# Seven block products for a down projection: the second block's down tiles by Strassen's scheme

**Profiler page.** How to read it: one execution, slowest core, us unless ns; L and a number is a source line. 1 busy time by engine, 2 the same in 40 slices (tenths; PEclk the granted TensorE clock), 3 DMA queues, 4 the chain that set the end, 5 groups by cost and what they waited for, 6 DMA issues and landing times.

```text
span 1018.8 us, 14751 instructions
## 1 busy us (share of the span) xinstructions
PE 1010.3 (99%) x5688; PEld 851.1 (84%) x5688; DVE 758.5 (74%) x1208; ACT 556.8 (55%) x848; POOL 232.6 (23%) x322
## 2 busy tenths in 40 slices
PE   9999999999999999999999999999999999999997
PEld 6877788888888877788888888998888888888886
DVE  6997568788777887578787778888865457766665
ACT  6575566545556466656554556845544455334433
POOL 0572600000000272800000004019947620000000
PEclk9999999999999999999999999999999999999999
DMA  9641545555554351365554544553445556564541
GB/s 362 232 159 59 176 155 207 190 182 207 194 180 173 114 218 42 125 221 193 212 195 177 207 168 163 171 201 119 170 150 184 204 186 227 191 214 174 182 149 41
DMA packets 27894, 180.24 MB, mean 177 GB/s; under 512 B 3120, under 2 KB 3248, under 8 KB 7472
## 3 DMA queue, kind: packets, MB, share of 16 engines
q1 hardware_dynamic: 27824, 179.30, 49.5%
HBM read 178.24 MB, written 1.05 MB: 176 GB/s over the span
## 4 chain that ended last, share of the span: by engine, by line
PE 97%; DVE 1%; ACT 1%; DMA 0%; issue 0%; SPq 0%; DVEq 0%
PE pb L747 17%; PE pb L752 10%; PE pb L609 9%; PE pb L610 9%; PE pb L612 8%; PE pb L772 6%; PE pb L771 6%; PE pb L773 6%; PE pb L754 3%; PE pb L1017 2%; PE pb L970 2%; PE pb L673 1%; PE pb L672 1%; PE pb L674 1%; PE pb L709 1%; PE pb L985 1%
## 5 line engine op out<-in xcount | busy, mean ns | idle before, releaser
L1895 DVE TENSOR_TENSOR wlo<-raw,whi 128x2048 fp32r<-128x2048 f32 (+1 forms) x125 | 282.8, 2265 | 102.4 <-ACT whi L1374 102.2
L1374 ACT ACTIVATE whi<-raw 128x2048 fp32r<-128x2048 f32 x159 | 298.5, 1881 | 60.5 <-PE pb L612 34.6
L2772 POOL TENSOR_TENSOR wlo<-raw,whi 128x256 fp32r<-128x256 f32 x268 | 206.8, 810 | 318.9 <-ACT whi L1374 315.2
L747 PE MATMUL pb<-hb,whi 128*128 128x512 f32 x770 | 183.7, 389 | 0.0
L747 PEld LDWEIGHTS pb<-hb,whi 128*128 128x128 f32 x770 | 144.6, 188 | 30.4
L609 PE MATMUL pb<-whi,hb 128*128 128x512 f32 x336 | 134.2, 399 | 0.1
L610 PE MATMUL pb<-wlo,hb 128*128 128x512 f32 x336 | 130.9, 390 | 0.0
L612 PE MATMUL pb<-whi,hb 128*128 128x512 f32 x320 | 124.9, 390 | 0.0
L752 PEld LDWEIGHTS pb<-hb,wlo 128*128 128x128 f32 x880 | 112.8, 191 | 4.3
L752 PE MATMUL pb<-hb,wlo 128*128 128x256 f32 x880 | 114.2, 283 | 0.0
L772 PE MATMUL pb<-wlo,gh 128*128 128x512 f32 x280 | 109.2, 390 | 0.0
(11 more groups left out here) (404 smaller groups left out, 1558.8 us busy)
## 6 DMA issues: line engine op xcount, KB each, us to landing
raw<-wst SPq DMA_DIRECT2D x159, 1024.0 KB, 4.8
raw<-wst SPq DMA_DIRECT2D x10, 512.0 KB, 4.3
gb<-gains SPq DMA_DIRECT2D x3, 512.0 KB, 6.4
XN<-xt SPq DMA_DIRECT2D x2, 512.0 KB, 5.3
X<-x SPq DMA_DIRECT2D x1, 1024.0 KB, 12.1
out<-X SPq DMA_DIRECT2D x4, 256.0 KB, 2.0
PQ<-prm SPq DMA_DIRECT2D x1, 909.0 KB, 4.5
raw<-wst SPq DMA_DIRECT2D x2, 256.0 KB, 7.3
```

The lines of the kernel that those rows point to most:

```text
L747: e.matmul(b[:, :], wh[:, k, s], hb2[:, k, :, :].rearrange("p i q -> p (i q)"), start=k == 0, stop=False)
L1374: e.activation(whi[:, split_slot(m), 0:w], raw[:, m % RAW, 0:w], ACT.Copy).then_inc(*hi(m))
L1895: e.tensor_tensor(wlo[:, split_slot(m), s], raw[:, m % RAW, s], whi[:, split_slot(m), s].bitcast(F32), ALU.subtract).then_inc(*lo_v(m))
L2772: g = e.tensor_tensor(wlo[:, split_slot(m), s], raw[:, m % RAW, s], whi[:, split_slot(m), s].bitcast(F32), ALU.subtract)
```

**Timings so far.**

| | before |
|---|---|
| time, median of 3 runs | 1020.32 us (1019.99 to 1020.34) |
| span of the profiled execution | 1018.8 us |
| TensorE (PE) busy | 1010.3 us (99%) |
| VectorE (DVE) busy | 758.5 us (74%) |
| ScalarE (ACT) busy | 556.8 us (55%) |
| GpSimd (POOL) busy | 232.6 us (23%) |
| HBM read | 178.24 MB, mean 176 GB/s |
| chain that ended last, PE's share | 97% |

**Task.**

```python
        u = rms_norm(h, norm_mlp_pre[l])
        hid = jnp.square(jax.nn.relu(jnp.einsum("btd,df->btf", u, w_up[l])))
        m = jnp.einsum("btf,fd->btd", hid, w_down[l])
        h = h + rms_norm(m, norm_mlp_post[l])
```

**Modification.** The down tile is laid out as four blocks of 128 hidden features by 512 outputs, and with the two token halves its product is written as seven block products instead of eight (the scheme of Strassen in Winograd's form). That needs four sums of token blocks and sums of weight blocks, each with high and low parts of their own. Of the four additions on weights in a tile, two are made by transfers that add to what lies in SBUF (issued by GpSimd, 256 KB each, the second into a block that a plain transfer has loaded first), and two by VectorE. The seven products keep seven PSUM banks open over all steps and are combined once at the end. One bank is left for the up tile, which is now computed as three 256-wide matmuls per piece and summed in PSUM; ScalarE takes its positive part and squares it. Split buffers are assigned anew, the order of the split work on ScalarE and VectorE changes, and GpSimd has no splits in this part.

```diff
+        def sums_parts(j):
+            if j == 15:
+                return odd_high[:, 0:1536], odd_low[:, 0:1536]
+            return shared_high, shared_low
+        PRODUCTB = {1: 5, 2: 6, 4: 7, 3: 4, 5: 1, 6: 2, 7: 3}
+        total_at = {(0, 0): sums_at[0][:, 0:512], (1, 0): sums_at[1][:, 0:512], (1, 1): sums_at[1][:, 512:1024],
+                    (0, 1): sums_at[1][:, 1024:1536]}
...
+        ups = [tile_at[2, "up", j, 0] for j in range(16)]
+        downs = [tile_at[2, "down", j, 0] for j in range(16)]
+        last_out = tile_at[2, "out", 1, 1]
+        ODD_SLOT = 3
         def split_slot(m):
+            if m in ups:
+                return nth[ups[ups.index(m) % 2]] % SPL
+            if m == downs[15]:
+                return split_slot(ups[14])
+            if m in downs:
+                return ODD_SLOT if downs.index(m) % 2 else nth[last_out] % SPL
             return nth[m] % SPL
         def slot_before(m):
+            if m in ups[2:]:
+                return ups[ups.index(m) - 2]
+            if m == downs[15]:
+                return ups[14]
+            if m in downs:
+                return downs[downs.index(m) - 2] if downs.index(m) > 1 else last_out
             return order[nth[m] - SPL] if nth[m] >= SPL else None
...
+            def narrow_block(j, i):
+                m = ups[j]
+                wh, wl = (w.rearrange("p (k c) -> p k c", k=8) for w in parts(m))
+                s, b = slice(128 * i, 128 * i + 128), up_half(j, i)
+                q.wait_ge(*hi[m])
+                bank_free(up_bank(j, i))
+                for k in range(8):
+                    e.matmul(b, wh[:, k, s], hh[:, k, :], start=k == 0, stop=False)
+                    e.matmul(b, wh[:, k, s], hl[:, k, :], start=False, stop=False)
+                q.wait_ge(*lo_of(m)[m])
+                for k in range(8):
+                    mm = e.matmul(b, wl[:, k, s], hh[:, k, :], start=False, stop=k == 7)
+                mm.then_inc(*(used(m) if i else half_used(m)))
+            def quarter_products(j, *names):
+                m = downs[j]
+                wh, wl = (w.rearrange("p (k c) -> p k c", k=4) for w in parts(m))
+                sh, sl = (w.rearrange("p (k c) -> p k c", k=3) for w in sums_parts(j))
+                ah, al = (g[:, j % 2, :, :].rearrange("p f (t q) -> p t f q", t=2) for g in (gh, gl))
+                th_, tl_ = (g[j % 2].rearrange("p (i q) -> p i q", i=4) for g in (tokens_high, tokens_low))
+                pair = {1: (ah[:, 0, 0, :], al[:, 0, 0, :], wh[:, 0, :], wl[:, 0, :]),
+                        2: (ah[:, 0, 1, :], al[:, 0, 1, :], wh[:, 1, :], wl[:, 1, :]),
+                        5: (th_[:, 1, :], tl_[:, 1, :], wh[:, 2, :], wl[:, 2, :]),
+                        3: (th_[:, 3, :], tl_[:, 3, :], wh[:, 3, :], wl[:, 3, :]),
+                        4: (ah[:, 1, 1, :], al[:, 1, 1, :], sh[:, 0, :], sl[:, 0, :]),
+                        6: (th_[:, 2, :], tl_[:, 2, :], sh[:, 1, :], sl[:, 1, :]),
+                        7: (th_[:, 0, :], tl_[:, 0, :], sh[:, 2, :], sl[:, 2, :])}
+                for n in names:
+                    if n in (1, 2, 3, 5):
+                        weights_ready(m)
+                    else:
+                        q.wait_ge(*sums_lo[j])
+                    if n in (1, 2, 4):
+                        q.wait_ge(*gl_done[m])
+                    else:
+                        q.wait_ge(*tokens_lo[j])
+                    b = PRODUCTB[n]
+                    if j == 0:
+                        bank_free(b)
+                    o, (high, low, w_high, w_low) = PB[b][:, :], pair[n]
+                    e.matmul(o, high, w_high, start=j == 0, stop=False)
+                    e.matmul(o, high, w_low, start=False, stop=False)
+                    mm = e.matmul(o, low, w_high, start=False, stop=j == 15)
+                    if j == 15:
+                        mm.then_inc(*product(n))
+                    elif n == 5:
+                        mm.then_inc(*used(m))
+                    elif n == 7:
+                        mm.then_inc(*sums_used(j))
...
-                for j in range(16):
-                    b = 2 * (j % 2)
-                    if j:
-                        wide(tile_at[2, "up", j, 0], (b, b + 1), lp)
-                    else:
-                        wide_by_k(tile_at[2, "up", 0, 0], (0, 1), lp, [hh_done[("lp", 2), "column", k] for k in range(8)])
-                    free[b], free[b + 1] = ff_sum[2, j, 0], ff_sum[2, j, 1]
-                    if j:
-                        down(tile_at[2, "down", j - 1, 0], j - 1, False)
-                for t in range(2):
-                    for n in range(2):
-                        down_quarter(2, t, n)
+                wide_by_k(ups[0], (0, 1), lp, [hh_done[("lp", 2), "column", k] for k in range(8)])
+                for i in range(2):
+                    free[up_bank(0, i)] = ff_low[2, 0, i]
+                for j in range(1, 16):
+                    narrow_block(j, 0)
+                    free[up_bank(j, 0)] = ff_low[2, j, 0]
+                    if j > 1:
+                        quarter_products(j - 2, 4, 6, 7)
+                    narrow_block(j, 1)
+                    free[up_bank(j, 1)] = ff_low[2, j, 1]
+                    quarter_products(j - 1, 1, 2, 3, 5)
+                quarter_products(14, 4, 6, 7)
+                quarter_products(15, 1, 2, 3, 6, 7, 4, 5)
...
+                def evict(j, i):
+                    q.wait_ge(*(used if i or not j else half_used)[ups[j]])
+                    if j > 1:
+                        q.wait_ge(*(squared_u if j > 2 else ff_glu)[(j - 2,) if j > 2 else (2, 0)])
+                    elif j:
+                        q.wait_ge(*squares[("lp", 2), 1, 1])
+                    e.activation(E[:, 2 * (j % 2) + i, 0:L if j else 2 * L], up_half(j, i),
+                                 ACT.Relu if j else ACT.Copy).then_inc(*ff_low(2, j, i))
+                def square_up(j):
+                    both = E[:, 2 * (j % 2):2 * (j % 2) + 2, 0:L]
+                    q.wait_ge(*ff_low[2, j, 1])
+                    if j > 1:
+                        q.wait_ge(*gl_done[downs[j - 2]])
+                        q.wait_ge(*tokens_sum[j - 2])
+                    e.activation((cc, th)[j % 2][:, :, :], both, ACT.Square).then_inc(*squared_u(j))
+                def quarters_high(j):
+                    q.wait_ge(*landed(downs[j]))
+                    q.wait_ge(*landing(s_t1, j))
+                    q.wait_ge(*used[slot_before(downs[j])])
+                    e.activation(parts(downs[j])[0], raw[:, downs[j] % RAW, :], ACT.Copy).then_inc(*hi(downs[j]))
+                def sums_high(j):
+                    q.wait_ge(*summed_w[j])
+                    q.wait_ge(*landing(s_q3, j))
+                    q.wait_ge(*(used[downs[13]] if j == 15 else sums_used[j - 1] if j else used[last_out]))
+                    e.activation(sums_parts(j)[0], sums_at[j % 2], ACT.Copy).then_inc(*sums_hi(j))
+                def features_high(j):
+                    q.wait_ge(*(squared_u[j] if j else ff_glu[2, j]))
+                    if j >= 2:
+                        q.wait_ge(*sums_used[j - 2])
+                    e.activation(gh[:, j % 2, :, :], (cc, th)[j % 2][:, :, :], ACT.Copy).then_inc(*gh_done(downs[j]))
+                    q.wait_ge(*tokens_sum[j])
+                    e.activation(tokens_high[j % 2], token_sums, ACT.Copy).then_inc(*tokens_hi(j))
+                square_half(n, 0)
+                square_half(n, 1)
+                quarters_high(0)
                 for j in range(16):
-                    ahead(2, "up", j, 0)
-                    if j == 0:
-                        square_half(n, 0)
-                        square_half(n, 1)
-                    z = (cc, th)[j % 2][:, :, :]
-                    q.wait_ge(*ff_glu[2, j])
-                    if j >= 2:
-                        q.wait_ge(*used[tile_at[2, "down", j - 2, 0]])
-                    e.activation(gh[:, j % 2, :, :], z, ACT.Copy).then_inc(*gh_done(tile_at[2, "down", j, 0]))
+                    evict(j, 0)
                     if j:
-                        ahead(2, "down", j - 1, 0)
-                ahead(2, "down", 15, 0)
-                for t in range(2):
-                    for c in range(2):
-                        post_square("post2", t, c, lambda t, n: last_down(2, t, n))
+                        features_high(j - 1)
+                    if j == 15:
+                        quarters_high(15)
+                    if j:
+                        sums_high(j - 1)
+                    evict(j, 1)
+                    if j:
+                        square_up(j)
+                    if j < 14:
+                        split(ups[j + 2])
+                    if 0 < j < 15:
+                        quarters_high(j)
+                features_high(15)
+                sums_high(15)
+                q.wait_ge(*product[1])
+                q.wait_ge(*squared_u[14])
```

(212 more changed lines are left out.)

**Predicted.** The prediction took a loop through down load, adding transfer and VectorE to bind: 8.8 plus 3 us, a step of 11.8, 0.8 longer. Over 13 or 14 steps that is 11 us, less 1 for the first steps: 1030 us, range 1012 to 1050.

**After the run.** Slower: a run takes 5.0% more time than it did.

The changed kernel took 1071.36 us (median of 4 runs, 1069.98 to 1071.82), against 1020.21 us before (median of 4): 51 us longer, ratio 1.0499 with the interval 1.0484 to 1.0514. The forecast was 1030 us, range 1012 to 1050.

The account below looks back on a forecast made before the run.

Parts of the forecast that it names:

- a loop would bind: Second block's feed-forward part: down-buffer loop through load, adding transfer and VectorE passes once a step, 11.8 us, 0.8 longer than before.
- I estimate 3 us: First adding transfer in the loop, issued by GpSimd: 3 us, against 2.0 us for a plain transfer of its 256 KB.
- The rest of the loop: Down load 4.8 us, VectorE's block sums 1.4 and split 2.3: 8.8 us with hops, without the adding transfer.
- the prediction's own sum: Steps 0.8 us longer over 13 or 14 steps make 11 us, less 1 us for the first steps: 1030 us.
- The load in the loop: Load of the next down tile, after VectorE's low split frees its buffer: 4.8 us.
- 1 us off for the first steps: Start of the changed part: 1 us subtracted from the 11 us that the longer steps add.
- the end behind the last matmul: Kernel's end after the last matmul: keeps about its length.
- strongest way to the other side: Adding transfer under 1.8 us or quicker load, TensorE stays the bound: 1012 us; faster by over 0.2% had chance 0.33.
- TensorE's step of 10.5 us: Second block's feed-forward part: TensorE's step falls from 11.01 to 10.5 us, so sixteen steps could save 8 us.
- VectorE's work fits into it: VectorE per step: two splits of 2.29 us, new adds and low parts, about 9.9 us in all, which alone would fit.
- the direction, slower: Whole kernel: slower by over 0.2%, chance 0.60; within 0.2%, 0.07; faster by over 0.2%, 0.33.

**Why the prediction was wrong.**

**The main cause, foreseen in kind and far too small in size.** The prediction said that a loop would bind: the low split of a down tile frees its buffer, the next down tile is loaded, a transfer issued by GpSimd adds one block to another in that buffer, VectorE waits for it, makes two sums, and splits the other down tile, once in every step. That is what happens, but the loop takes 14.2 us, where TensorE needs 10.5, and so the kernel took 1071.4 us against 1020.2 before. With the first adding transfer replaced by a VectorE addition, and nothing else changed but the waits on it, the kernel took 1026.5 us in place of 1071.4, and a step 10.56 us in place of 14.25. This kernel has more work on VectorE than the changed one, so that work isn't the cause. Eleven steps of that difference are 40.6 of the 44.8 us. With the same transfers and only VectorE's split put ahead of the wait, it took 1042.5 us. There the loop passes once in two steps, but its load and its adding transfer now overlapped others and took 6 to 7 us each, so that a step still took 12.0 us; with the up tiles' loads cut to a quarter as well, it took 1026.9 us.

**The term that failed: "I estimate 3 us" for the adding transfer.** It had been raised from the 2.0 us in which 256 KB of output land at the kernel's end, where the DMA engines have little else to do (busy a tenth of the time in the last fortieth of the kernel before). Measured were 5.3 us in the median, 5.4 us up to VectorE's start in the step read from the trace. The rest of the loop was put at 8.8 us and took 8.8: 5.1 from the load's issue to that of the adding transfer, 3.6 for VectorE's sums and split. So this one term is the whole error of a step, 14.2 us in place of 11.8. Put into the prediction's own sum, 14.2 us would give about 1063 us; the other 8 us are at the two ends. Of the 5.3 us, 1.7 are company: with the up tiles' loads cut to a quarter it landed in 3.6 us and the kernel took 1051.2 us. These loads start about 2 us ahead of it. Another 0.8 us are the addition: as a plain copy from the same queue it landed in 4.5 us and the kernel took 1060.6 us. The two were tried one at a time, so that they need not add up. If they do, about 3 us are left, with GpSimd's own 0.87 us for the issue in them; what these are made of was not tried.

The Trainium skill, page "DMA: Bandwidth & Descriptors", section "Anatomy of one DMA — SWDGE (gpsimd) path", fits a transfer issued by GpSimd as 2.0 us plus its bytes at 436 GB/s; an estimate by it for 256 KB is 2.6 us. The shortest in this stage was 3.6 us, so the measurement decides. The Trainium skill, same page, section "Issuing engines are not separate DMA queues", says that transfers issued by ScalarE, SyncE or GpSimd run on the same 16 DMA engines and interleave. The trace agrees: 5.3 us beside 1 MB loads and 3.6 us beside short ones.

**The load in the loop was put at 4.8 us, and rightly.** The down loads landed in 4.8 to 5.1 us. Only the up loads, outside the loop, were longer (5.6 to 6.5).

**The two ends.** The prediction took 1 us off for the first steps and let the end behind the last matmul keep its length. Instead the changed kernel lost 6.7 us up to the end of the fourth up tile, and from its last matmul to the end it took 8.8 us against 5.3. With the loop out of the way (the kernel with VectorE's third addition) the start lost even more, 8.9 us: for 6.4 us in one piece TensorE stood waiting for the low part of the first activations, which VectorE makes after two splits and two rounds of sums. From the last up tile to the end this kernel took 19.2 us against 16.3. So it is 6 us slower than the kernel before, though its steps are 0.45 us shorter. The prediction's strongest way to the other side was that the transfers are quick, TensorE stays the bound, and the time is 1012 us. As built this was out of reach even without the loop: 12 us of losses at the two ends were missing from that sum. No run changed either end alone.

**What was right.** TensorE's step of 10.5 us: measured 10.56 where it was full. VectorE's work fits into it: even with a third addition it was busy 97% of such a step, some 10.3 us. Right too were the direction, slower, and that the loop through the adding transfer would bind. The second adding transfer, outside the loop, was rightly left out of the sum: without it the kernel took 1069.2 us.

**What to carry to other kernels.**

Before a transfer is put between a load and the work that frees the next load, add up that whole loop and compare it with the bound of a step; here the seven products saved 0.45 us a step and the loop cost 3.7. The place of a wait in an engine's order can count for more than the amount of work. Here moving one split ahead of it won 29 us, and an addition on VectorE, the fullest engine beside TensorE, instead of the transfer won 45. For the landing time of a transfer take one from the stage where it will run, beside the loads that will be in flight, and price the first and last step of a software pipeline separately from the steady ones.

**What the runs showed of the hardware.**

How long a transfer takes depends on what is in flight beside it. In the changed kernel the down loads start when the transfers before them have landed, and took 4.8 to 5.1 us; up loads of the same size, issued 3 us behind them, took 5.6 to 6.5. With the wait moved behind the split, loads and adding transfers of neighbouring steps overlap: between 880 and 1000 us the 1 MB loads took 6.0 to 8.9 us and the adding transfer 6.7 in the median in place of 5.3. So the shorter step (12.0 us) gave part of its gain back through slower transfers. The mean busy share of the DMA engines rose from 0.70 to 0.82, but it doesn't tell the length by itself: at 0.75 the 1 MB loads took 5.6 us in the median (the kernel with VectorE's third addition), and at 0.72 the down loads took 6.8 (the wait moved and the up loads cut to a quarter).

TensorE's clock fell after some of its waits. Its rows in the changed kernel, after 3.4 us of idling:

```profile
965.41 0.77 PE L862 MATMUL pb<-whi,gh 128*128 128x512 f32 x1 [3.36 <-DVE gl L2925]
965.97 0.63 PE L863 MATMUL pb<-wlo,gh 128*128 128x512 f32 x1
966.40 0.63 PE L864 MATMUL pb<-whi,gl 128*128 128x512 f32 x1
966.83 0.63 PE L862 MATMUL pb<-whi,gh 128*128 128x512 f32 x1
```

The matmuls start 0.43 us apart, where they started 0.23 us apart at 951.54; it is the lower of the two levels, 1.2 GHz. The granted clock was 0.90 between 880 and 1000 us and 1.00 before the change. The twelve matmuls of this block take 2.4 us longer by it, an estimate from these starts; with them TensorE's step is 12.9 us, still below the loop's 14.2, so the clock costs little while the loop binds. How much of the loss at the start is due to the clock was not measured apart.
